# A two-layer hybrid decoder step: the mixers' weight tiles issued from ScalarE's queue

## The diff under test

ACT gets a branch for stage `wl` that does what SP's branch did, for tiles in the ring `mr`; SP keeps only the tiles in the ring `fr`. The waits, the buffers, the places in the stage list and the bytes are the same.

```diff
@@ def scalar(act): @@
+                elif stage == "wl" and not cast_in(a[0]) and PLACE[a[0]][0] == "mr":
+                    tile, = a
+                    n, name = wcols(tile), slot_of(tile)[0]
+                    before = tile_before(tile)
+                    act.wait_ge(*got(*last_use(before)))
+                    if cast_in(before):
+                        act.wait_ge(*at(slot_of(before)[0] + "s", KEPT.get(before, before)))
+                    t0 = (tile[0], 0, tile[2])
+                    if l or not cast_in(t0):
+                        act.wait_ge(*at("wx%d" % (image_of(tile) % 23), l))
+                    else:
+                        act.wait_ge(*at(slot_of(t0)[0] + "s", t0))
+                    act.e.dma_start(out=wbuf(tile).c(0, 8 * n), in_=wimg(tile)).then_inc(*up16(name, tile))
                 elif stage == "turn" and a[0] % 2 == 0:
@@ def sync(sp): @@
-                elif stage == "wl" and not cast_in(a[0]):
+                elif stage == "wl" and not cast_in(a[0]) and PLACE[a[0]][0] == "fr":
```

## What the kernel has to compute

```python
def decoder_layer(x, hist_a, s0, hist_c, p):
    mix = token_mixers(x, ...)      # z = x @ w_in (1024 x 2576), four mixers A B C D on its columns,
                                    # y = concat(y_a, y_b, y_c, y_d) @ w_out (1024 x 1024)
    x = layer_norm(ALPHA * x + mix, ln1_g, ln1_b)
    h = jnp.square(jax.nn.relu(x @ w_ff1)) @ w_ff2        # 1024 -> 4096 -> 1024
    x = layer_norm(ALPHA * x + h, ln2_g, ln2_b)
# applied DEPTH = 2 times, to the prompt group and to the sample group
```

## The kernel as it stood

| what | value |
|---|---|
| time, three runs | median 1856.05 us, 1704.01 to 1915.11 us |
| profiled execution, its own time | 1710.59 us |
| its span, slowest core (core 1) | 1709.0 us (all cores 1698.0 to 1709.0) |
| mean granted TensorE clock, core 1 | 0.969 |
| PE busy | 1555.6 us (91%) |
| DVE busy | 859.4 us (50%) |
| ACT busy | 685.0 us (40%) |
| chain that ended last, by engine | PE 68%, DMA 13%, DVE 9%, issue 6%, ACT 2%, POOL 1% |
| chain, loads of images | `DMA s_fr<-wc` 5%, `DMA s_mr<-wc` 2% |
| loads of images | `s_fr<-wc` x118, `s_mr<-wc` x47 (41 of 1024 KB, 6 of 1056 KB) |

### Profiler output for the unedited kernel

The page is one execution under the profiler, slowest core; times in us unless marked ns, Lnnn a source line. Parts: engine busy times, 40 slices in busy tenths (PEclk is TensorE's granted clock), DMA queues, the critical chain, the costliest instruction groups (busy, mean ns, idle before and its releaser), DMA issues.

```text
span 1709.0 us, 29158 instructions; the slowest of 8 cores (1698.0 to 1709.0 us)
## 1 busy us (share of the span) xinstructions
PE 1555.6 (91%) x9762; PEld 797.7 (47%) x9762; DVE 859.4 (50%) x1858; ACT 685.0 (40%) x1268; POOL 164.3 (10%) x184
## 2 busy tenths in 40 slices
PE   4768999988987999999999998999999899999996
PEld 2334454544444544444445553455444445444453
DVE  2743536652655355755355353563544654365325
ACT  3235344353433444336352353434362253435233
POOL 1210111110111011111001010010100100000000
PEclk9888999999999999999999998999999999999998
DMA  9999799896879789997999358424932454524332
GB/s 170 234 180 174 213 163 198 180 212 205 180 134 154 174 251 204 231 158 197 229 215 170 102 176 244 171 101 147 267 137 100 128 189 138 185 100 149 124 123 87
DMA packets 104113, 294.48 MB, mean 172 GB/s; under 512 B 17154, under 2 KB 67842, under 8 KB 80130
## 3 DMA queue, kind: packets, MB, share of 16 engines
q1 hardware_dynamic: 48546, 236.20, 42.3%
q0 software_dynamic: 54720, 56.14, 27.1%
q10 hardware_dynamic: 704, 0.29, 0.1%
HBM read 311.28 MB, written 68.62 MB: 222 GB/s over the span
## 4 chain that ended last, share of the span: by engine, by line
PE 68%; DMA 13%; DVE 9%; issue 6%; ACT 2%; POOL 1%; SPq 0%; DVEq 0%; ACTq 0%; POOLq 0%
PE pst L833 37%; PE pst L1124 24%; DMA s_fr<-wc 5%; DVE s_acc L1382 3%; DMA s_fr<-w_in 2%; PE pst L1056 2%; DMA x<-s_acc 2%; DMA s_mr<-wc 2%; DMA wc<-s_fr 1%; DMA wc<-s_mr 1%; PE pst L1105 1%; DVE s_acc L1385 1%; DVE s_hbuf L1698 1%; DMA yp<-s_acc 0%; PE pst L893 0%
## 5 line engine op out<-in xcount | busy, mean ns | idle before, releaser
L1124 PE MATMUL pst<-s_fr,s_hbuf 128*128 128x512 bf16 x2176 | 508.1, 384 | 15.6 <-DMA s_fr<-wc 14.5
L833 PE MATMUL pst<-s_xbF,s_fr 128*128 128x512 bf16 (+1 forms) x2560 | 511.6, 352 | 8.7 <-ACT s_sring L1341 4.9
L833 PEld LDWEIGHTS pst<-s_xbF,s_fr 128*128 128x128 bf16 x2560 | 230.3, 99 | 247.7 <-issue 24.5
L1341 ACT ACTIVATE s_sring<-pst 128x512 f32<-128x512 f32 x320 | 169.8, 533 | 426.0 <-PE pst L833 355.6
L1124 PEld LDWEIGHTS pst<-s_fr,s_hbuf 128*128 128x128 bf16 x2176 | 209.8, 99 | 254.9 <-issue 33.1
L833 PE MATMUL pst<-s_xbM,s_mr 128*128 128x512 bf16 (+1 forms) x1200 | 236.0, 345 | 6.5 <-ACT scr L1188 2.7
L1705 DVE SCALAR_TENSOR_TENSOR s_acc<-s_acc,pst 128x512 f32<-128x512 f32 x204 | 138.6, 685 | 190.8 <-PE pst L1124 190.6
L833 PEld LDWEIGHTS pst<-s_xbM,s_mr 128*128 128x128 bf16 x1200 | 107.0, 98 | 118.1 <-issue 10.6
L1698 DVE TENSOR_TENSOR s_hbuf<-s_sring 128x512 bf16<-128x512 f32 x120 | 73.3, 611 | 168.1 <-ACT s_sring L1341 168.0
L1344 ACT ACTIVATE s_hbuf<-s_sring 128x512 bf16<-128x512 f32 x200 | 113.1, 566 | 18.7 <-ACT s_sring L1341 0.4
L833 PE MATMUL pst<-s_mr,s_ymix 128*128 128x512 bf16 x480 | 112.2, 379 | 0.3 <-ACT scr L1188 0.3
(11 more groups left out here) (177 smaller groups left out, 1256.1 us busy)
## 6 DMA issues: line engine op xcount, KB each, us to landing
s_fr<-wc SPq DMA_DIRECT2D x118, 1024.0 KB, 7.1
s_mr<-wc SPq DMA_DIRECT2D x41, 1024.0 KB, 10.4
wc<-w_ff POOLq DMA_DIRECT2D x22, 1024.0 KB, 30.0
wc<-s_fr SPq DMA_DIRECT2D x15, 1024.0 KB, 11.5
s_fr<-w_ff POOLq DMA_DIRECT2D x10, 1024.0 KB, 14.0
x<-s_acc SPq DMA_DIRECT2D x17, 512.0 KB, 6.5
s_acc<-x SPq DMA_DIRECT2D x17, 512.0 KB, 7.9
s_acc<-xp SPq DMA_DIRECT2D x16, 512.0 KB, 11.0
```

Source lines behind the costliest of these rows:

```text
L833: ins = pe.e.matmul(out, lhsT, rhs, start=start and i == 0, stop=stop and i == len(pieces) - 1, **kw)
L1124: ins = pe.e.matmul(b.c(0, 512), hidden(k, q, hc, c * 128, 128), w.c(hc * 512, 512), start=hc == 0, stop=hc == 7)
L1341: act.e.activation(r.c(0, tn), bank("up", k, q, hc, t).c(0, tn), AF.Relu).then_inc(*free("up", k, q, hc, t))
```

## A guess before measuring

PE was taken to bound the kernel, busy 1555.6 of 1709.0 us. Cost 3 less credit 7 gave -4 us, 0.2%, so from the median of 1856.05 us it predicted 1852 us, range 1692 to 1908 us.

## On the chip

Change in run time: +0.83%.

The change made the kernel slower: 1718.32 us median of four runs (1714.79 to 1891.4) against 1780.03 us of four runs before (1702.14 to 1915.11). Both medians are of fast and slow runs, the slow ones with a lower granted clock on the cores of a die; fast runs set against fast runs, the ratio is 1.0083, 95% interval [1.0051, 1.0114]. Measured again beside the kernel before, with more runs, it was 1.0099 [1.0082, 1.0117], about 17 us of 1708.

A forecast was written before the change was run, and what follows sets the result against it.

The forecast's parts named there:

- Within 2%: Whole kernel, like against like: time within 2% of before, chance 0.92; faster by over 2% 0.03, slower 0.05.
- What bounds the kernel: PE, busy 1555.6 of 1709.0 us; waits for the moved tiles 9.4 us, for feed-forward tiles 17.1 us.
- ScalarE can issue the tile up to 11 us earlier, so 7 us come back: Mixers' loads behind SyncE's loads of x: ScalarE lacks those waits, so 7 of PE's 9.4 us are credited.
- Earlier feed-forward tiles and shared DMA engines net to nothing: SyncE's queue and DMA engines: some feed-forward tiles start earlier, both load kinds may share engines; nothing net, by estimate.
- The cost of 47 issues, 3 us by estimate: ScalarE's queue: 47 issues at 0.32 us, 15.0 us; about a fifth may reach PE through a later eviction.
- The strongest way to slower: ScalarE held 10.7 us at four issues stops evictions; PE lacks PSUM banks; about 43 us longer, 1899 us; no separate chance.

The follow-up runs named there:

- the 47 small transfers: Against the kernel before, weight loads stay on SyncE; ScalarE moves 16 KB at each of the 47 places, waits included; ratio 1.0013 [0.999, 1.0036].

## Afterwards

### Why the prediction was wrong

**The outcome and its cause.** The kernel became 0.83% slower [0.51%, 1.14%], and 0.99% [0.82%, 1.17%] when measured again. The cause is that the mixers' tiles left SyncE's ordered queue, and their transfers moved in time against the crowded junctions between blocks: three forward, ahead of loads of x, and 30 back by more than 2 us. With only the three tiles on ScalarE that it issues earlier, the kernel was 0.19% slower [0.04%, 0.35%]. PE's waits for mixers' tiles fell from 8.5 to 2.7 us, but its waits at the transposes, whose banks VectorE frees only after a load of x has landed, grew from 1.9 to 10.8 us (here and below, waits are of the mean core in one execution). With only the 44 others, which come late or as before, it was 0.41% slower [0.2%, 0.61%], and PE waited 12.5 us for mixers' tiles. With all 47 on ScalarE and placed up to 48 us ahead of use the time was back, ratio 0.9984 [0.996, 1.0007]: gains of 5.0 and 3.4 us at two junctions made up for losses of 2.9 and 2.8 us that stayed at two others. Placed up to 26 us ahead it was the worst, 1.0124 [1.0104, 1.0145]: at the junction that was followed, two of the tiles were then issued among the stores and loads of x, and PE's waits for feed-forward tiles grew from 14.6 to 23.6 us over the kernel.

**The forecast.** It was a gain of 4 us, 0.2%: 7 us credited against 3 us of cost. The median of 1718.32 us lies within 1692 to 1908 us, but that range came from the spread of the runs before, 1704.01 to 1915.11 us, and says nothing on the change; nor does the distance to the 1852 us that was named, since that started from their median of 1856.05 us. Within 2% was right, and the direction was wrong.

**What bounds the kernel: right, but read too small.** PE bounds it, and its waits for these tiles were 9.4 us in two waits on the core that was read. I took this as what there was to win. It was not a bound on what there was to lose. At a junction PE also waits for feed-forward tiles, and for banks that stand behind loads of x, and a tile moved there makes these late.

**"ScalarE can issue the tile up to 11 us earlier, so 7 us come back": this step failed.** Of PE's waits for mixers' tiles, 2.2 us came back (8.5 to 6.3 us), and 0.5 us when measured again. The step was read from one place, where SyncE stood for 11.43 us at loads of x, and carried to the sum. There it held: the tile was issued 5.9 us earlier, and that stretch gained 1.0 to 2.5 us. With the three early tiles alone even 5.8 us of these waits came back. But only 3 of 47 tiles came earlier by more than 2 us, and 30 came later by more than 2 us. SyncE's other entries are few, so it stands at a load before the buffer is free; ScalarE comes there behind its evictions. On one core, at a junction near 1214 us, PE waited 5.6 us for a late tile instead of 1.3 us, and the matmuls after the longer wait took 6.26 us instead of 3.65 for the same 32, at a granted clock of 0.57 instead of 1.00. That junction lost 3.0 to 3.8 us. The stretch from 141 to 301 us lost 2.5 to 3.3 us, about half of it in waits for late tiles and half in waits for rows of x.

**"Earlier feed-forward tiles and shared DMA engines net to nothing": this step failed too, and it is the larger term.** Feed-forward tiles were waited for 3.2 us less (14.6 to 11.4 us), and the transposes waited 9.0 us more (1.9 to 10.9 us), a net loss of 5.8 us. Two junctions lost 2.3 and 1.8 us, and 2.5 and 3.3 us with nothing but the three early tiles moved. At one of them the stretch from the stores of x to the next feed-forward load grew from 9.7 to 12.6 us. The Trainium skill, in "DMA: Bandwidth & Descriptors", section "Issuing engines are not separate DMA queues", says that transfers started by ScalarE, SyncE or GpSimd end up on the same 16 DMA engines and interleave. The traces agree: with the tile in ScalarE's queue a store of x in SyncE's took 12.4 us to land instead of 9.5, and VectorE's wait for a load of x grew from 5.45 to 9.52 us.

**The cost of 47 issues, 3 us by estimate: not contradicted.** ScalarE's issues took 0.33 us each, 15.3 us in all, and with these issues and waits alone, moving almost nothing, the kernel took 1.0013 of the time before [0.999, 1.0036], about 2 us, with zero well inside.

**The strongest way to slower was the wrong one.** It had ScalarE standing at loads and PE out of banks, with 43 us. No issue of ScalarE's took longer than 0.337 us, and the 47 issues with all their waits cost about 2 us. PE did wait for banks, but for those that VectorE frees behind loads of x. The two ways to slower that happened were not named: ScalarE arriving late because it is busy elsewhere, and a tile that overtakes the loads of x.

**What stays open.** The two halves add to 0.60%, below the 0.83% and 0.99% of the whole. A cost of ScalarE's own inside the interval of the 47 small transfers would close it; no run shows it. No run separates the transfer of an early tile from SyncE coming sooner to its own next loads. The placement of 48 us was not run with SyncE as the issuer, so part of its gain may have nothing to do with the queue. The stretches and waits were read from one execution of each kernel, two of the change.

### What to carry to other kernels

When a transfer moves to another engine's queue, compare where the two engines stand when they reach it: one with few entries waits ahead of the work, one with many arrives behind it, and the same place in a list of stages is then another time. Ask of each moved transfer whether it lands before, in or after the stretch where the DMA engines are full, move its place with it, and look at what the others there then wait for. A queue in order is also a schedule: what stood last in it was kept out of the way of what PE needed first. The waits for the transfers that are moved say what can be won; what can be lost is in the waits of the others.

### What was not expected of the hardware

Where the 47 loads stood in ScalarE's list moved the time more than the 47 issues did: 0.9984 with up to 48 us of lead, 1.0124 with up to 26 us, 1.0013 for the issues with almost nothing to move. The tiles also landed sooner once ScalarE issued them, 9.1 us in the median of one core instead of 11.6, while the kernel was slower: time from issue to landing says little without the issue's own time.
